# Three-product fp32r matmuls with stationary weights: x's high and low parts streamed as one product, halves summed on VectorE

## The edit

In the "F" chunks and in gate and up, each stationary block of high weights takes x's high and low parts in one product of 512 columns (two parts of 256) into the two halves of a bank; the low weights take x's high part (256 columns) into the first half. So one block of 128 features fills a bank. VectorE adds the halves while it moves them to SBUF: two reductions per "F" chunk in place of ScalarE's copy, one over two banks for gate and one for up. Silu then works in SBUF. Each feature block of an "F" chunk alternates between banks 0 and 1, and gate has banks 0 and 1, up 2 and 3, for every p.

```diff
-        xthi = at("xT_hi", [P, KT, S], f32r)
-        xtlo = at("xT_lo", [P, KT, S], f32r)
+        xT2 = at("xT_parts", [P, 2, KT, S], f32r)
+        xthi, xtlo = xT2[:, 0, :, :], xT2[:, 1, :, :]
...
+            def mm_parts(bank, a, b2, first, last):
+                eng.matmul(ps[:, bank, :].rearrange("p (b s) -> p b s", b=2), a[0], b2, start=first, stop=False)
+                return eng.matmul(ps[:, bank, 0:S], a[1], b2[:, 0, :], start=False, stop=last)
...
                 if a["form"] == "F":
                     for f in range(n_ // P):
+                        wait_bank(eng, u + f)
                         for k in range(kt):
                             xt_part(a, f == 0, k)
-                            last = mm3(ps[:, u % 2, f * S:(f + 1) * S], parts(w, slice(None), k, slice(f * P, (f + 1) * P)),
-                                       parts(xT, slice(None), k), k == 0, k == kt - 1)
+                            last = mm_parts((u + f) % 2, parts(w, slice(None), k, slice(f * P, (f + 1) * P)), x2[:, :, k, :],
+                                            k == 0, k == kt - 1)
+                        if f == 0:
+                            last.then_inc(unit_done, 1)
...
                 elif kind in ("gate", "up"):
                     p = a["p"]
-                    if p >= 2:
-                        eng.wait_ge(silu_done if kind == "gate" else hid_done, p - 1)
-                    b = (2 * p + (kind == "up")) % 4
+                    if p:
+                        eng.wait_ge(gate_sum if kind == "gate" else up_sum, p)
+                    b = 2 * (kind == "up")
...
+            def summed(dst, bank):
+                return eng.tensor_reduce(dst.rearrange("p (f s) -> p f s", f=2),
+                                         ps[:, bank:bank + 2, :].rearrange("p f (b s) -> p f s b", b=2), AX.X, ALU.add)
...
+                elif a["form"] == "F":
+                    for f in range(2):
...
+                        eng.wait_ge(*product[u + f])
+                        eng.tensor_reduce(dst, ps[:, (u + f) % 2, :].rearrange("p (b s) -> p s b", b=2), AX.X, ALU.add)\
+                           .then_inc(unit_dve, 1)
                 for name, k in a["ex"]:
                     extra(name, k, l, a)
...
+                elif kind == "gate":
+                    p = a["p"]
+                    eng.wait_ge(chunk_used, a["c"] + 1)
+                    summed(sg[:, p % 2, :], 0).then_inc(gate_sum, 1)
                 elif kind == "up":
                     p = a["p"]
                     eng.wait_ge(chunk_used, a["c"] + 1)
+                    summed(hh[:, p % 2, :], 2).then_inc(up_sum, 1)
+                    eng.wait_ge(up_sum, p + 1)
                     eng.wait_ge(silu_done, p + 1)
-                    tt(hh[:, p % 2, :], ps[:, (2 * p + 1) % 4, :], sg[:, p % 2, :], ALU.mult).then_inc(hid_done, 1)
+                    tt(hh[:, p % 2, :], hh[:, p % 2, :], sg[:, p % 2, :], ALU.mult).then_inc(hid_done, 1)
```

More of the change, by code:

```diff
@@ L246, in hybrid_trunk @@
         wml = at("mlstm_w", [P, MH, 3 * P], off=g0 + 16448)
-        mthi = at("memT_hi", [P, KT, NM], f32r, off=g0)
-        mtlo = at("memT_lo", [P, KT, NM], f32r, off=g0 + KT * NM * 4)
+        mT2 = at("memT_parts", [P, 2, KT, NM], f32r, off=g0)
+        mthi, mtlo = mT2[:, 0, :, :], mT2[:, 1, :, :]
         mem = at("mem", [P, TT, D], off=g0 + 2 * KT * NM * 4)
@@ L446, in hybrid_trunk @@
         row_seq, y_back, route_gates = sem("choice_seq"), sem("y_rows_back"), sem("route_gates")
+        gate_sum, up_sum = sem("gate_summed"), sem("up_summed")
         zero_made, m_comb, m_tab = sem("zero_rows_made"), sem("moe_combined"), sem("moe_tables")
@@ L458, in hybrid_trunk @@
                 a["u"] = len(gunits)
-                gunits += ["act"] * (1 if a["q"] is None else TT)
+                gunits += ["dve"] * 2 if a["form"] == "F" else ["act"] * (1 if a["q"] is None else TT)
             elif kind == "branch":
@@ L472, in hybrid_trunk @@
         for kind, a in plan:
-            if kind == "unit" and a["q"] is None:
+            if kind == "unit" and a["q"] is None and a["form"] != "F":
                 product[a["u"]] = (chunk_used, a["c"] + 1)
-            elif kind == "unit" and a["q"] == 1:
+            elif kind == "unit" and a["q"] != 0:
                 n_unit_done += 1
@@ L561, in evac @@
         def evac(l, kind, i=None):
-            found = [a["u"] + (a["q"] or 0) for k_, a in plan if k_ == "unit" and a["l"] == l and a["to"][0] == kind
-                     and (i is None or a["to"][1] == i)]
-            return read_count(found[-1])
+            found = [a["u"] + (a["q"] or 0) + (a["form"] == "F") for k_, a in plan if k_ == "unit" and a["l"] == l
+                     and a["to"][0] == kind and (i is None or a["to"][1] == i)]
+            return unit_dve if gunits[found[-1]] == "dve" else unit_act, read_count(found[-1])
         def split_now(c):
@@ L844, in unit @@
                     return
+                if a["form"] == "F":
+                    for name, k in a["ex"]:
+                        extra(name, k, l, a)
+                    return
                 eng.wait_ge(*product[u])
                 src = ps[:, u % 2, :]
[L847 to L858, removed]
+                if kind == "vd":
+                    act(vd[:, :, i * UC:(i + 1) * UC], src.rearrange("p (f s) -> p f s", f=2)).then_inc(unit_act, 1)
                 else:
@@ L950, in _ @@
                     p = a["p"]
-                    eng.wait_ge(chunk_used, a["c"] + 1)
-                    if p >= 2:
-                        eng.wait_ge(hid_done, p - 1)
-                    act(sg[:, p % 2, :], ps[:, (2 * p) % 4, :], ACT.Silu).then_inc(silu_done, 1)
+                    eng.wait_ge(gate_sum, p + 1)
+                    act(sg[:, p % 2, :], sg[:, p % 2, :], ACT.Silu).then_inc(silu_done, 1)
                 elif kind == "up":
@@ L1109, in unit @@
                 w = weights(c)
-                if a["q"] != 1:
+                if a["q"] != 1 and a["form"] != "F":
                     wait_bank(eng, u)
                 xT = (mthi, mtlo) if a["src"] == "mem" else XT
+                x2 = mT2 if a["src"] == "mem" else xT2
                 if a["form"] == "F":
                     for f in range(n_ // P):
+                        wait_bank(eng, u + f)
                         for k in range(kt):
                             xt_part(a, f == 0, k)
-                            last = mm3(ps[:, u % 2, f * S:(f + 1) * S], parts(w, slice(None), k, slice(f * P, (f + 1) * P)),
-                                       parts(xT, slice(None), k), k == 0, k == kt - 1)
+                            last = mm_parts((u + f) % 2, parts(w, slice(None), k, slice(f * P, (f + 1) * P)), x2[:, :, k, :],
+                                            k == 0, k == kt - 1)
+                        if f == 0:
+                            last.then_inc(unit_done, 1)
                 elif a["form"] == "W":
@@ L1147, in extra @@
                 elif name == "memA":
-                    eng.wait_ge(unit_act, evac(l, "qx"))
+                    eng.wait_ge(*evac(l, "qx"))
                     if k >= 2:
@@ L1192, in extra @@
                     eng.wait_ge(sw_ml, MH * l + k + 1)
-                    eng.wait_ge(unit_act, evac(l, "vml"))
+                    eng.wait_ge(*evac(l, "vml"))
                     eng.wait_ge(mix_read, mix)
@@ L1201, in extra @@
                     if name == "dS":
-                        eng.wait_ge(unit_act, evac(l, "kd"))
+                        eng.wait_ge(*evac(l, "kd"))
                         eng.wait_ge(sw_ml, MH * (l + 1))
@@ L1344, in _ @@
                             xt_part(a, f == 0, k)
-                            last = mm3(ps[:, b, f * S:(f + 1) * S], parts(w, slice(None), k, slice(f * P, (f + 1) * P)),
-                                       parts(XT, slice(None), k), k == 0, k == KT - 1)
+                            last = mm_parts(b + f, parts(w, slice(None), k, slice(f * P, (f + 1) * P)), xT2[:, :, k, :],
+                                            k == 0, k == KT - 1)
                     last.then_inc(chunk_used, 1)
@@ L1582, in conv @@
             def conv(l, ci, u):
-                eng.wait_ge(unit_act, read_count(u))
+                eng.wait_ge(unit_dve, read_count(u + 1))
                 for j in (3, 2, 1, 0):
@@ L1613, in unit @@
                     link(eng.memset(convx[:, :, :, 0:3], 0.0))
+                elif a["form"] == "F":
+                    for f in range(2):
+                        if kind in ("qm", "km2"):
+                            ci = i + 2 * (kind == "km2")
+                            if ci >= 2:
+                                eng.wait_ge(conv_acc, 4 * l + ci - 1)
+                            dst = convx[:, ci % 2, f, 3:3 + S]
+                        else:
+                            dst = {"km": kmT, "qx": qx, "qd": qd, "kd": kd}[kind][:, 2 * i + f, :]
+                        eng.wait_ge(*product[u + f])
```

(2 more changed lines are left out.)

## The program it belongs to

```python
for layer in range(2):
    u = rmsnorm(x, norm_mix[layer])
    proj = u @ w_in[layer]      # q_m k_m v_m o_m if_m q_d k_d v_d q_x gates
    qk = silu(causal_conv4(concat([q_m, k_m])))
    h_m = mlstm(qk, v_m, if_m);  h_d = dilated_attention(q_d, k_d, v_d)
    h_x = memory_attention(q_x, rmsnorm(mem) @ w_mem_kv[layer])
    merged = sum(g_b * (h_b @ w_br_b) for b in (m, d, x))
    x = x + merged @ w_out[layer]
    u = rmsnorm(x, norm_ffn[layer])
    x = x + (swiglu(u) if layer == 0 else moe_top2_of_8(u))
return rmsnorm(x, norm_final)
```

## The kernel as it stood

| | |
|---|---|
| median of three runs | 1792.53 us (1792.44 to 1792.61) |
| profiled execution, own time / span | 1794.22 / 1792.4 us |
| TensorE matmul busy | 1764.7 us, 98% |
| VectorE busy | 1368.2 us, 76% |
| ScalarE busy | 1069.3 us, 60% |
| mean granted TensorE clock | 0.996 |
| chain that ended last: TensorE / VectorE / ScalarE | 90% / 4% / 4% |

### Its profile

How to read it: one execution, slowest core, us unless ns; L and a number is a source line. 1 busy time by engine, 2 the same in 40 slices (tenths; PEclk the granted TensorE clock), 3 DMA queues, 4 the chain that set the end, 5 groups by cost and what they waited for, 6 DMA issues and landing times.

```text
span 1792.4 us, 24408 instructions
## 1 busy us (share of the span) xinstructions
PE 1764.7 (98%) x9409; PEld 1508.2 (84%) x9409; DVE 1368.2 (76%) x1282; ACT 1069.3 (60%) x914; POOL 66.9 (4%) x88
## 2 busy tenths in 40 slices
PE   8999999999999999999999999999999999999997
PEld 7998888999999988887888888888888888888875
DVE  7677557454556775577888888888888888888897
ACT  5543444444345434437777677686686776866774
POOL 2000000200000000001420000000000000000100
PEclk9999999999999999999999999999999999999999
DMA  6544445965545444467999999999999999999994
GB/s 222 186 146 160 141 142 193 354 198 188 188 151 179 152 157 139 158 207 252 398 395 375 389 382 375 388 371 375 378 381 380 378 368 385 384 372 377 396 394 154
DMA packets 246811, 506.64 MB, mean 283 GB/s; under 512 B 11344, under 2 KB 64720, under 8 KB 246736
## 3 DMA queue, kind: packets, MB, share of 16 engines
q1 hardware_dynamic: 241376, 486.20, 75.9%
q0 software_dynamic: 4352, 15.74, 2.3%
q10 hardware_dynamic: 1008, 3.67, 0.5%
HBM read 489.85 MB, written 15.73 MB: 282 GB/s over the span
## 4 chain that ended last, share of the span: by engine, by line
PE 90%; DVE 4%; ACT 4%; issue 2%; DMA 0%; ACTq 0%; SPq 0%; DVEq 0%
PE ps L1040 28%; PE ps L1042 27%; PE ps L1041 27%; PE ps L1046 4%; ACT w_hi_new L773 2%; DVE w_lo L1518 1%; PE ps L1402 1%; ACT w_hi L773 1%; PE ps L1268 1%; DVE w_lo L1513 1%; PE ps L1219 0%; DMA raw<-in_w_mem_kv_dram 0%; DVE w_lo_new L1518 0%; PE ps L1062 0%; PE ps L1388 0%
## 5 line engine op out<-in xcount | busy, mean ns | idle before, releaser
L773 ACT ACTIVATE w_hi<-raw 128x2048 fp32r<-128x2048 f32 x316 | 590.1, 1897 | 128.3 <-PE ps L1042 77.0
L1518 DVE TENSOR_TENSOR w_lo<-raw,w_hi 128x2048 fp32r<-128x2048 f32 x192 | 432.8, 2287 | 61.3 <-ACT w_hi L773 61.2
L1513 DVE TENSOR_TENSOR w_lo<-raw,w_hi 128x2048 fp32r<-128x2048 f32 x121 | 277.0, 2292 | 175.6 <-ACT w_hi L773 175.2
L1041 PE MATMUL ps<-w_lo,xe_hi 128*128 128x512 f32 x640 | 249.1, 389 | 0.0
L1518 DVE TENSOR_TENSOR w_lo_new<-raw_new,w_hi_new 128x2048 fp32r<-128x2048 f32 x96 | 217.0, 2287 | 24.0 <-ACT w_hi_new L773 23.9
L1040 PE MATMUL ps<-xT_hi,w_hi 128*128 128x256 f32 x736 | 211.6, 288 | 0.0
L1041 PE MATMUL ps<-xT_lo,w_hi 128*128 128x256 f32 x736 | 208.2, 283 | 0.0
L1042 PE MATMUL ps<-xT_hi,w_lo 128*128 128x256 f32 x736 | 208.2, 283 | 0.0
L1040 PE MATMUL ps<-w_hi,xe_hi 128*128 128x512 f32 x480 | 190.8, 397 | 1.6 <-DVE w_lo L1518 1.6
L1042 PE MATMUL ps<-w_hi,xe_lo 128*128 128x512 f32 x480 | 187.3, 390 | 0.0
L773 ACT ACTIVATE w_hi_new<-raw_new 128x2048 fp32r<-128x2048 f32 x96 | 179.8, 1914 | 1.9 <-DMA raw_new<-in_moe_w_gate_dram 1.2
(11 more groups left out here) (336 smaller groups left out, 2983.8 us busy)
## 6 DMA issues: line engine op xcount, KB each, us to landing
raw<-in_moe_w_up_dram SPq DMA_DIRECT2D x96, 1024.0 KB, 6.6
raw<-in_moe_w_down_dram SPq DMA_DIRECT2D x80, 1024.0 KB, 6.3
raw<-in_moe_w_gate_dram SPq DMA_DIRECT2D x64, 1024.0 KB, 6.6
raw<-in_w_in_dram SPq DMA_DIRECT2D x62, 1024.0 KB, 5.1
raw_new<-in_moe_w_gate_dram SPq DMA_DIRECT2D x48, 1024.0 KB, 6.5
raw_new<-in_moe_w_down_dram SPq DMA_DIRECT2D x32, 1024.0 KB, 6.9
raw_new<-in_moe_w_up_dram SPq DMA_DIRECT2D x16, 1024.0 KB, 6.8
raw<-in_ffn_w_gate_dram SPq DMA_DIRECT2D x11, 1024.0 KB, 5.3
```

The costliest lines, as they stand in the source:

```text
L773: return eng.activation(dst, src, func, **kw)
L1041: eng.matmul(dst, a[0], b[1], start=False, stop=False)
L1513: tt(lo[c % RAW][:, 0:kt * n_], raw[c % RAW][:, 0:kt * n_], hi[c % HI][:, 0:kt * n_].bitcast(f32), ALU.subtract).then_inc(lo_done, 1)
L1518: tt(lo_moe[m % MRAW][:, :], raw_moe[m % MRAW][:, :], hi_moe[m % MHI][:, :].bitcast(f32), ALU.subtract)\
```

## Measured

The edit cost 2.5% of the run time.

The changed kernel takes 1837.60 us (median of four runs, 1837.28 to 1837.96) against 1792.49 us before, a ratio of 1.0249 (95% interval 1.0237 to 1.0261). The forecast was 1799 us with a range to 1812.

The account below looks back on a forecast made before the run. The prediction took TensorE to bound both changed stages: 1792.5 us before, minus 11 for cheaper products, plus 18 for waits in two layers, gives 1799.5 us, likeliest 1799, range 1784 to 1812.

Parts of the forecast that it names:

- its sign: Whole kernel: the change makes it slower, chance 0.63; within 0.2% 0.15, faster 0.22.
- TensorE bounds both stages: Mixers' F chunks and gate/up: TensorE sets the time; 800 triples at 0.014 us less each gain 11 us.
- only a fixed part per product can be saved: Joined products: columns stay equal, about 14 ns saved per triple, which goes from 0.362 to about 0.348 us.
- the feed-forward layer has room for its sums: Gate and up: a round of 17 us of TensorE has room for two VectorE sums of about 1.2 us each.
- a VectorE late by more than 2 us holds TensorE: Mixers: split plus two sums take 3.7 us; a step with over about 2 us of other work holds TensorE.
- The waits after the first convolution: Each mixer, behind the first convolution: TensorE waits about 3 us, part of 9 us per layer.
- those around the last two convolutions: Each mixer, around the last convolution: TensorE waits of 2 and 3 us, part of 9 us per layer.
- the wait of 1 us in the row tables: Each mixer, in the row tables: TensorE waits 1 us, part of 9 us per layer.
- The start may lose 1 to 2 more: Start of the kernel, where VectorE is nearly full: 1 to 2 us more may be lost.
- The way to the other side: Heavy mixer steps: VectorE's work overlaps TensorE's products, waits shrink to 2 us, kernel takes 1784 us; chance of faster 0.22.

## Looking back

### Why the prediction was right in its sign and far too small

The main cause of the 45 us: emptying the mixers' PSUM banks was given to VectorE, which works in order and is often late there. The same small banks emptied by ScalarE (half of each bank copied, nothing added) took 1796.7 us; the changed kernel took 1837.6. With the sums merely placed ahead of each step's weight split, and all work the same, it took 1815.1.

- That TensorE bounds both stages, and that only a fixed part per product can be saved, held. The size was off: the two products that replace three were to take 0.348 us and take 0.353 in most chunks (0.347 in a few), against 0.360 for the three (0.362 in the forecast), so the gain by this pace is some 5 us and not 11. By the starts of the same products it was 1.5 us in the feed-forward layer, of 5 forecast, and 1.4 in each mixer where ScalarE emptied the banks, of 6 forecast in the mixers together. Laying x's two parts side by side in memory changed nothing (1838.0 us).
- That the feed-forward layer has room for its sums held: with the change made there alone the kernel took 1791.5 us, ratio 0.9992 (0.9983 to 1.0002).
- That a VectorE late by more than 2 us holds TensorE, because a bank must be free within half a chunk, was the right mechanism, and it gave the right sign. The waits after the first convolution (3 us forecast) cost 3.6 and 3.9 us in the two mixers, 1.5 us of the second at half clock, those around the last two convolutions (5 us forecast) 3.8 in each.
- The step that failed in the mixers is the wait of 1 us in the row tables, the mLSTM's small tables behind the convolutions. It came to 8.6 us in the first mixer and 8.3 in the second, half-clock stretches among them included; TensorE's waits for the sums there are 10.9 us over both mixers, of 2 forecast. The forecast has no wait through ScalarE: ScalarE waited for VectorE's tables, did 2.9 us of exponentials, and only then made the high part for which VectorE idled 4.75 us, with full banks behind it in its queue. The kernel before shows the same idle 4.75 us, at 129 to 133.7 us. Moving the sums ahead of the split brought back 12.4 us of the 16 in the first mixer.
- "The start may lose 1 to 2 more" failed by most: it lost 11 us. TensorE began the second memory chunk 4.5 us late, for the sums of the first, which stood behind weight splits, and waited 2.7 us for those of the second, which stood behind x's statistics, a stretch of over 7 us, and a split; they ended at 38 us, where ScalarE had begun to copy that chunk at 28.6. The second memory chunk and the value product behind it, both partly at half clock, made the other 3.8 us. With VectorE emptying the old, whole banks the start lost 10.8 us. With the statistics moved behind the second sums the first product on x was still 7.8 us late, for the first wait and half clock stayed.
- The clock was no term of the sum. Six stretches, 27.2 us together, ran at a granted clock of 0.50, 1.2 GHz, in or right behind waits for VectorE; with TensorE busy for 24.1 us of them, up to 12 of the 45 us are work done at half speed. No run separates the half clock from the waits that it comes with.
- Nor was the end: 2.3 us were lost behind the last product, where VectorE idles 3.7 us instead of 1.4 and the profile shows nothing that it waits for.
- The way to the other side that was named, VectorE's work overlapping the products so that the waits shrink to 2 us, did not happen. The range, up to 1812 us, had no room for a wait that passes through a second engine or for the clock.

Open: why two products take 0.353 us in most chunks and 0.347 in a few, and why VectorE idles longer before the end of the final norm.

### What to carry to other kernels

Before giving an engine the emptying of a PSUM bank, ask what stands ahead of it in that engine's order at each step, waits for other engines included; its mean busy share (78% here) says nothing of that. Put the work that frees a bank ahead of work that is wanted only steps later: that alone was worth 22.5 us here. And price a small bank and a late reader together: the kernel lost 4 us with small banks and ScalarE as their reader, 29 with whole banks and VectorE, 45 with small banks and VectorE. Where the order of another engine's work sets when yours may start, follow the wait through it.

### What the runs showed of the hardware

- A wait of 2 us was followed by half clock in one mixer and not in the other. TensorE's timeline just before 130.6 us in the changed kernel:

```profile
129.84 0.47 PE L1041 MATMUL ps<-xT_parts,w_hi 128*128 128x512 f32 x1 [1.97 <-DVE q_dT L1634]
```

  From 130.6 us the granted clock is 0.50 for 3.4 us. The same wait in the second mixer, at 637.5 us and 1.97 us too, was followed by no drop. Another wait there, of 2.06 us before 584.3 us, was: the clock is 0.50 from 584.6 us.
- With each product on new fp32r weights, starts in the kernel before are 0.120 us apart at 256 columns and 0.227 at 512 (ten products from 213.32 to 215.59 us), which is the columns at 2.4 GHz (0.1067 and 0.2133) and 13 to 14 ns. The Trainium skill ("TensorE: Matmul & The Clock Gate", section "Wait — 56ns, not 53.3ns?") gives about 2.5 ns beyond the columns for back-to-back matmuls at the full clock; the rows here have 13 to 14, and they decide for this kernel.
- The same instructions at the same granted clock, 1.00, have two paces, 0.347 and 0.353 us for a product of 512 columns and one of 256: with the change in the feed-forward layer alone the first holds for four chunks from 328 us on, the second from 356 us to the layer's end.
